# Own rows picked by a scaled selection matrix between key blocks, and the weight pieces after it in a new order

### Which function is being tuned?

```python
x = first_block(...)                                   # 256 x 2048, ends in rms_norm(h, final_g)
# second layer, its input projections
rq, rk, rv, rg, mq, mk, mv, mo, mg, gr, gm = split(_modulate(x, norm1_g, sh1, sc1) @ w_in)   # rms norm, then scale and shift
crq, crk, crv, ..., cmk, ... = split(_modulate(ctx, norm1_g, csh1, csc1) @ w_in)
# mLSTM queries and keys pass a centred convolution over three neighbouring tokens
qk = silu(dwconv_centred(concatenate([q, k]), conv_w))
x = x + gt1 * merge(retention_out(yr, rg), mlstm_out(ym, mo), gr, gm, ...)
x = x + gt2 * peer(_modulate(x, norm2_g, sh2, sc2), ...)   # top 16 experts of 16384 for each of 8 heads
```

### Which lines change?

`pick_rows` no longer reads the normed and turned rows. VectorE scales the selection matrix by each token's norm factor (`picked`, 34 columns: the own 32 and one neighbour on each side, where there were three sets of 32), and TensorE multiplies the unnormed rows with it after 8 context key blocks. The rows are turned in eight steps of two blocks each in three banks, between key blocks and own pieces. Own pieces start ahead of the first key chunk's token blocks: 4 before them, 12 among them, 8 in the second key chunk. Four cells outside the ring are used for early pieces up to the 16th, and key piece 4 of the first chunk is issued behind own piece 12 where it was behind 5. ScalarE and VectorE split key pieces 2 and 3 later, behind the last gate and the norm; the squares, the loads of `pick` and `dist` and their semaphores move with this.

```diff
-        FREE_AT = {2: 8, 3: 9, 4: 10, 5: 11, **{...
+        FREE_AT = {2: 10, 3: 11, 4: 8, 5: 9, 8: 10, 9: 11, 10: 8, 11: 9, 14: 10, 15: 11, **{...
-        CELLS = [6, 7, None, None, None, None, 6, 7] + [4, 5, 6, 7] * (EARLY - 2)
+        CELLS = [6, 7, None, None, None, None, 6, 7, None, None, None, None, 6, 7, None, None, 6, 4, 5, 7, 6, 4, 5, 7]
+        NEAR = OWN + 2
...
-                    if at < 40:
-                        sp.wait_ge(a_normed, DEPTH + 2)
+                    if at < 4:
+                        sp.wait_ge(half_done["pe"], piece_done(DEPTH - 1, SLOTS - 1))
+                    elif at < 6:
+                        sp.wait_ge(x_square, DEPTH + 2)
...
-            KEY_BEFORE = {6: ((0, 3), (1, 0)), 12: ((1, 1),), 16: ((1, 2),), 20: ((1, 3),)}
+            KEY_BEFORE = {13: ((0, 3),), 15: ((1, 0),), 20: ((1, 1),), 22: ((1, 2),), 23: ((1, 3),)}
...
                     def pick_rows():
-                        pe.wait_ge(tile_low, x_tile(8))
-                        pe.wait_ge(own_consts, 48)
+                        pe.wait_ge(a_normed, DEPTH + 2)
...
-                                mm = pe.matmul(ps[:, 4 + k // 4, (k % 4) * 96:(k % 4) * 96 + 96], xs[:, s, k * P:(k + 1) * P],
-                                               pick[:, s].rearrange("p e n -> p (e n)"), start=(s == 0), stop=(s == NT - 1))
+                                mm = pe.matmul(ps[:, 4 + k // 4, (k % 4) * NEAR:(k % 4 + 1) * NEAR], hx_1[:, s, k * P:(k + 1) * P], picked[:, s, :],
+                                               start=(s == 0), stop=(s == NT - 1))
...
-                    turn_rows(0)
+                    for k in range(2 * PIECE_KT):
+                        key_block(k, (2, 3), bank_of)
+                    pick_rows()
+                    key_block(8, (2, 3), bank_of)
+                    key_block(9, (2, 3), bank_of)
+                    for u in range(3):
+                        turn_rows(u)
+                    key_block(10, (2, 3), bank_of)
+                    turn_rows(3)
+                    early_piece(0)
+                    turn_rows(4)
+                    key_block(11, (2, 3), bank_of)
+                    turn_rows(5)
+                    early_piece(1)
+                    turn_rows(6)
                     pe.wait_ge(evac[1], EVAC_END)
                     gate_rows(1, 3)
-                    turn_rows(1)
+                    turn_rows(7)
+                    early_piece(2)
+                    early_piece(3)
...
-                        if k == PIECE_KT - 1:
-                            pick_rows()
-                        elif k == 2 * PIECE_KT - 1:
-                            early_piece(0)
-                            early_piece(1)
-                        elif k == 2 * PIECE_KT + 1:
-                            early_piece(2)
-                        elif k == 3 * PIECE_KT - 1:
-                            early_piece(3)
+                        if k % PIECE_KT < 3:
+                            early_piece(4 + 3 * j + k % PIECE_KT)
+                        if k == 2:
+                            pe.wait_ge(tile_low, x_tile(8))
                             gate_rows(0, 6)
-                            early_piece(4)
-                        elif j == 3:
-                            early_piece(5 + k % PIECE_KT)
...
-                        if k < KT - 1:
-                            early_piece(9 + k)
+                        if k % 2 == 0:
+                            early_piece(4 * PIECE_KT + k // 2)
```

On VectorE, at the end of the first stack:

```diff
+                    use_gate(DEPTH - 1, 3)
+                    split_dve(dve, 0, 1)
                     dve.wait_ge(x_square, DEPTH + 2)
...
+                    for s in range(NT):
+                        near = pick[:, s].rearrange("p e n -> p (e n)")
+                        dve.tensor_scalar(picked[:, s, 1:1 + OWN], near[:, OWN:2 * OWN], x_roots[:, 2 + s:3 + s], None, ALU.mult)
+                        a = dve.tensor_scalar(picked[:, s, 0:NEAR:NEAR - 1], near[:, 0:3 * OWN:3 * OWN - 1], x_roots[:, 2 + s:3 + s], None, ALU.mult)
+                    a.then_inc(a_normed, 1)
                     for half in range(2):
                         ...
+                    split_dve(dve, 0, 2)
```

More of the change, by code:

```diff
@@ L625, in build_program @@
         pick = mask[:, 176:368].rearrange("p (s e n) -> p s e n", s=NT, e=3)
-        xown = z[:, 6144:7680].rearrange("p (k n) -> p k n", k=KT)
+        xown = z[:, 6144:6688].rearrange("p (k n) -> p k n", k=KT)
+        picked = z[:, 6720:6788].rearrange("p (s n) -> p s n", s=NT)
         part_early, part_late = (z[:, c0:c0 + 1024].rearrange("p (a n) -> p a n", a=2) for c0 in (13328, 9728))
@@ L632, in build_program @@
         rq_rows = z[:, 13328:13456]
-        raw_q = act[:, 10240:10624].rearrange("p (b e n) -> p b e n", b=4, e=3)
+        raw_q = act[:, 10240:10376].rearrange("p (b n) -> p b n", b=4)
         mqT = mask[:, 0:128].rearrange("p (h n) -> p h n", h=M_HEADS)
@@ L703, in build_program @@
         FREE_CELLS = [z[:, 0:PIECE], z[:, 7680:7680 + PIECE], z[:, 11280:11280 + PIECE], act[:, 8192:8192 + PIECE], z[:, 4096:4096 + PIECE]]
-        FREE_AT = {2: 8, 3: 9, 4: 10, 5: 11, **{42 + n: 8 + n for n in range(5)}, **{55 + n: 8 + n for n in range(5)}, 68: 10, 69: 12, 70: 11}
+        FREE_AT = {2: 10, 3: 11, 4: 8, 5: 9, 8: 10, 9: 11, 10: 8, 11: 9, 14: 10, 15: 11, **{42 + n: 8 + n for n in range(5)}, **{55 + n: 8 + n for n in range(5)}, 68: 10, 69: 12, 70: 11}
         CYCLE = (0, 1, 4, 5, 6, 7, 2, 3)
-        CELLS = [6, 7, None, None, None, None, 6, 7] + [4, 5, 6, 7] * (EARLY - 2)
+        CELLS = [6, 7, None, None, None, None, 6, 7, None, None, None, None, 6, 7, None, None, 6, 4, 5, 7, 6, 4, 5, 7]
         n_cells = 0
@@ L735, in own_loads, with row_bank @@
             return sum(cell_of(m) == i for m in range(PIECES * len(OWN_CHUNKS)))
+        NEAR = OWN + 2
+        def row_bank(u):
+            return 5 + u % 3
         def own_bank(c):
@@ L821, in build_program @@
         layer_loads = sem("layer_loads")
-        h1_sum = sem("h1_sum")
+        rows_added = sem("rows_added")
         em_full = sem("em_full")
@@ L931, in load_own @@
                         sp.wait_ge(att_made, 1)
-                    elif at >= 55:
+                    elif at >= 55 or at < 40:
                         last = max(m for m in FREE_AT if m < at and FREE_AT[m] == i)
@@ L985, in _ @@
                         pool.wait_ge(at_done, HEADS * (l + 1))
+                        if l + 1 == DEPTH:
+                            pool.dma_start(pick.rearrange("p s e n -> p (s e n)"), t["pick"]).then_inc(consts_p, 16)
                         for e in range(4):
@@ L1016, in _ @@
                     pool.wait_ge(gate_used, 4 * DEPTH)
-                    pool.dma_start(pick.rearrange("p s e n -> p (s e n)"), t["pick"]).then_inc(own_consts, 16)
                     pool.dma_start(trig_own.rearrange("p f n -> p (f n)"), t["trig_own"]).then_inc(own_consts, 16)
@@ L1021, in _ @@
                     pool.wait_ge(keys_read, 4)
-                    pool.dma_start(dist.rearrange("p d i n -> p (d i n)"), t["dist"]).then_inc(own_consts, 16)
-                    pool.wait_ge(consts_p, 16 * 6)
+                    pool.wait_ge(consts_p, 16 * 7)
+                    pool.dma_start(dist.rearrange("p d i n -> p (d i n)"), t["dist"]).then_inc(consts_p, 16)
                     keys_ = rk_rows[:, 0:NT, :].rearrange("p t (h d) -> p t h d", h=R_HEADS)
@@ L1222, in turn_h1 @@
                     def turn_h1(l, n4):
-                        pe.wait_ge(h1_sum, 4 * l + n4 + 1)
+                        pe.wait_ge(rows_added, 4 * l + n4 + 1)
                         if n4:
@@ L1403, in _, with turn_rows @@
                 elif name == "second":
[L1404 to L1418, removed]
+                    def turn_rows(u):
+                        pe.wait_ge(a_normed, DEPTH + 3 + u // 4)
+                        if u < 3:
+                            pe.wait_ge(xo_made, u + 2)
+                        else:
+                            pe.wait_ge(tile_low, x_tile(u - 2))
+                        for j in range(2):
+                            k = 2 * u + j
+                            for s in range(NT):
+                                mm = pe.transpose(ps[:, row_bank(u), j * TOK + s * P:][:, 0:P], xs[:, s, k * P:(k + 1) * P], ident[:, :])
+                        mm.then_inc(tile_full, 1)
                     def gate_rows(c, bank):
@@ L1476, in x_tile_own @@
                     def x_tile_own(k):
-                        return xown[:, k, OWN:2 * OWN]
+                        return xown[:, k, 1:1 + OWN]
                     def query_piece(c, j):
@@ L1551, in early_piece @@
                         if c == 0 and j == 0:
-                            pe.wait_ge(xo_made, 4)
+                            pe.wait_ge(xo_made, 5)
+                        elif c == 1 and j == 0:
+                            pe.wait_ge(tile_low, x_tile(7))
                         if c >= 2 and j == 0:
@@ L1559, in early_piece @@
```

(94 more changed lines are left out.)

8 lines of the change are left out of this document (4 added, 4 removed).

### Where does the old version spend its time?

The page is one execution under the profiler, slowest core; times in us unless marked ns, Lnnn a source line. Parts: engine busy times, 40 slices in busy tenths (PEclk is TensorE's granted clock), DMA queues, the critical chain, the costliest instruction groups (busy, mean ns, idle before and its releaser), DMA issues.

```text
span 1921.2 us, 23776 instructions; the slowest of 8 cores (1913.8 to 1921.2 us)
## 1 busy us (share of the span) xinstructions
PE 1703.1 (89%) x9289; PEld 1215.3 (63%) x9289; DVE 1118.1 (58%) x2035; ACT 700.6 (36%) x1142; POOL 114.9 (6%) x141
## 2 busy tenths in 40 slices
PE   7999999999999999999999999999999855654444
PEld 5777777788877877787778877776784421121111
DVE  5676676575767667667657567972264420055333
ACT  5334535365345433453546444651242100011001
POOL 1000000000000000000000100000100010035230
PEclk9999999999999999999999999999999976556555
DMA  8966466767697797858898998755999999989997
GB/s 244 317 229 236 174 241 240 245 241 258 217 297 278 237 310 230 234 165 237 237 262 237 243 294 290 274 186 187 313 336 338 336 337 335 340 287 337 332 341 269
DMA packets 74400, 515.87 MB, mean 269 GB/s; under 512 B 8512, under 2 KB 8672, under 8 KB 14128
## 3 DMA queue, kind: packets, MB, share of 16 engines
q1 hardware_dynamic: 58976, 421.88, 67.1%
q0 software_dynamic: 15312, 92.46, 15.1%
HBM read 511.95 MB, written 2.36 MB: 268 GB/s over the span
## 4 chain that ended last, share of the span: by engine, by line
PE 69%; DMA 23%; DVE 5%; issue 1%; ACT 1%; SPq 0%; POOL 0%; POOLq 0%; ACTq 0%; DVEq 0%
PE ps L1370 15%; PE ps L1375 15%; PE ps L1371 14%; DMA pool<-in_stream_dram 11%; DMA pool<-in_up_dram,z 8%; PE ps L1468 3%; PE ps L1649 2%; DMA act<-first_layer 2%; PE ps L312 2%; PE ps L356 2%; PE ps L314 1%; PE ps L313 1%; PE ps L1250 1%; PE ps L1112 1%; DMA act<-in_stream_dram 1%; DMA r<-in_b_ada_dram 1%
## 5 line engine op out<-in xcount | busy, mean ns | idle before, releaser
L2333 DVE TENSOR_TENSOR pool_r<-pool,pool_r 128x1024 fp32r<-128x1024 f32 x352 | 414.3, 1220 | 142.4 <-ACT pool_r L1848 139.5
L1848 ACT CAST pool_r<-pool 128x1024 fp32r<-128x1024 f32 x352 | 351.8, 1051 | 275.7 <-DMA pool<-in_stream_dram 252.6
L1370 PE MATMUL ps<-pool_r,h_r 128*128 128x512 f32 x1024 | 415.8, 406 | 6.1 <-DVE z L2360 3.2
L1371 PE MATMUL ps<-pool_r,act_r 128*128 128x512 f32 x960 | 376.9, 393 | 0.0
L1375 PE MATMUL ps<-pool_r,h_r 128*128 128x512 f32 x1024 | 275.9, 391 | 2.6 <-DVE pool_r L2333 2.6
L1370 PEld LDWEIGHTS ps<-pool_r,h_r 128*128 128x128 f32 x1024 | 193.7, 189 | 80.2 <-issue 30.3
L1375 PEld LDWEIGHTS ps<-pool_r,h_r 128*128 128x128 f32 x1024 | 192.7, 188 | 45.2 <-DVE pool_r L2333 3.8
L1371 PEld LDWEIGHTS ps<-pool_r,act_r 128*128 128x128 f32 x960 | 181.7, 189 | 36.7 <-issue 0.7
L373 DVE SCALAR_TENSOR_TENSOR wsmall<-pool,cols,wsmall 128x512 f32<-128x512 f32 x240 | 180.2, 751 | 19.2 <-DMA pool<-in_stream_dram 12.3
L1468 PE MATMUL ps<-pool,z 128*32 128x512 f32 x720 | 121.9, 777 | 45.3 <-DMA pool<-in_stream_dram 42.4
L1371 PE MATMUL ps<-pool_r,z_r 128*128 128x512 f32 x352 | 139.2, 396 | 0.0
(11 more groups left out here) (532 smaller groups left out, 2359.8 us busy)
## 6 DMA issues: line engine op xcount, KB each, us to landing
pool<-in_stream_dram SPq DMA_DIRECT2D x383, 1024.0 KB, 8.2
z<-in_stream_dram SPq DMA_DIRECT2D x13, 1024.0 KB, 17.7
r<-in_w_ple_dram POOLq DMA_DIRECT2D x8, 512.0 KB, 9.4
act<-in_stream_dram SPq DMA_DIRECT2D x4, 1024.0 KB, 19.4
act<-in_w_uq_dram POOLq DMA_DIRECT2D x6, 576.0 KB, 10.3
act<-in_w_ukv_dram POOLq DMA_DIRECT2D x4, 768.0 KB, 11.2
act<-in_x_dram SPq DMA_DIRECT2D x4, 512.0 KB, 7.5
act<-in_x_dram POOLq DMA_DIRECT2D x4, 512.0 KB, 7.2
```

What stands on the lines that cost most here:

```text
L1370: pe.matmul(ps[:, 2 * par + s, :], x_high, high_, start=(k == 0), stop=False)
L1371: pe.matmul(ps[:, 2 * par + s, :], x_low, high_, start=False, stop=False)
L1848: sc.copy(pool_r[:, RAW + w % HIGH, :], pool_f[:, i % RAW, :]).then_inc(half_high, 1)
L2333: dve.tensor_tensor(pool_r[:, i % RAW, :], pool_f[:, i % RAW, :], pool_r[:, RAW + w % HIGH, :], ALU.subtract).then_inc(half_low, 1)
```

### How fast was the old version?

| what | value |
|---|---|
| median of 3 runs | 1932.91 us (1914.1 to 1934.14) |
| span of the profiled execution | 1921.2 us (cores 1913.8 to 1921.2) |
| granted TensorE clock, dies | 0.920 and 0.920 |
| TensorE busy | 1703.1 us (89%) |
| VectorE / ScalarE busy | 1118.1 us (58%) / 700.6 us (36%) |
| read from HBM | 511.95 MB, 268 GB/s over the span |
| chain that ended last | PE 69%, DMA 23%, DVE 5% |

### Did it help?

Change in run time: +0.73%.

The changed kernel took 1943.99 us (median of 20 runs), the kernel before 1933.53 us (median of 20). The ratio is 1.0073 with a 95% interval from 1.0039 to 1.0106: slower by 0.7%, where 1926 us had been forecast. The measured 1943.99 us is also outside the forecast range.

A forecast was written before the change was run, and what follows sets the result against it. TensorE was taken as the limit from 1250 to about 1520 us, then the stream of pieces. About 6 us from the stream and 1 us net from TensorE, 7 us with both, gave 1926 us, range 1909 to 1938 us.

The forecast's parts named there:

- 34 columns instead of 96 save about nothing.: Pick and query products on TensorE: time taken as loading of 128x128 weights, 231 ns per pick product, so fewer columns save about nothing.
- The comparison that the step was drawn from: Pick on TensorE: transposes of 128 columns take about as long as its products, 231 ns each, taken as weight loading.
- TensorE about 1 us earlier: TensorE's net share: waits on the turned rows go, a hold at the fifth key block comes; 1 us earlier.
- The waits on the turned rows that were to go: TensorE's waits on the turned rows, about 3 us, were claimed to disappear.
- the 2 us feared: Fifth key block: the later split of key piece 2 should hold it for about 2 us.
- The stream of weights as the gain, 6 us: DMA stream: own pieces are read while the engines have room, which leaves a gain of about 6 us.
- The bound by which it was worked out: Second key chunk: own piece 25 waits for its twelfth block, near 1391 us, in both kernels, which caps the stream's gain.
- the 8 us counted: Transfers in flight at the twelfth block: 8.8 us to land, some 2 to 3 pieces of 3.1 us, which could be taken away.
- 2 us had been taken off: Twelfth block of the second key chunk: it comes later with more own pieces ahead, losing about 2 us of the stream's gain.
- The limit behind 1527 us is the stream: From 1527.90 to 1706 us the chain is nothing but stream pieces.
- The way to the other side: Reordered VectorE and ScalarE queues hold TensorE some 10 us longer at split, pick and turn, using up the stream's lead; 1937 us.
- its 1937 us: The kernel's time if the reordered VectorE and ScalarE queues hold TensorE by some 10 us more than counted.

### Why was the prediction wrong?

The forecast was 7 us faster; the kernel became 0.73% slower (interval 0.39% to 1.06%). **The main cause is the width of two kinds of matrix product.** The change cut the pick (the products that select a core's own rows) and the query products of the mLSTM from 96 to 34 columns. On every core TensorE's granted clock then fell from 1.00 to 0.50, that is from 2.4 to 1.2 GHz, during either, although the engine was busy for 4.00 of 4.00 us in the windows of the fall. With that cut alone, in the old order of work, the kernel took 1935.48 us against 1925.13 us, a ratio of 1.0064 (1.0024 to 1.0104). With the new order and both kinds of product widened to 102 columns, by reading the moving operand three times over, it ran at 1.0016 (0.9970 to 1.0062) of the kernel before, where the changed kernel on the same chip ran at 1.0099 (1.0056 to 1.0142).

Point by point:

- *"34 columns instead of 96 save about nothing."* Half right, and the step that failed. The time of such a product is indeed that of its 128x128 weights: at full clock the 32 products of the pick took 7.38 us with 96 columns and 7.28 us with 102, and the weight loads of the query products start 112 ns apart (median) with 34, 96 and 102 columns alike. The Trainium skill, "TensorE: Matmul & The Clock Gate", section "LDWEIGHTS (loading the stationary operand)", says that a weight load takes time by its number of columns, about that number divided by 1.2, in ns. The trace agrees for the distance from load to load: 112 ns against 107 by that rule (an estimate from the page's figure); one load by itself lasts 192 ns. The comparison that the step was drawn from, that a transpose takes about as long as a product of the pick, doesn't hold: 16 transposes took 1.91 us, 119 ns each, against 231 ns, since such a product has two weight loads. What failed is that I took "saves nothing" for "costs nothing". The clock was treated as given, and it answers to what the engine is fed. At half clock the loads start 213 ns apart. The fall stretched the pick from 7.38 to 10.95 us on core 7, held the next key products at 0.63 us where they take 0.39, and stretched the query products from 16.0 to 23.2 us in the mean of the cores. Against both kinds wide, on the same chip, the last stream piece came 3.8 us later with only the query products narrow and 4.0 us later with only the pick narrow.
- *TensorE about 1 us earlier.* Wrong sign even at full clock: with 102 columns the first query product came 143.8 us behind the first key block, where it was 142.4 before. The waits on the turned rows that were to go came to 1.7 us before the change, not 3. Small waits on VectorE moved rather than went: 0.4 us at the fifth key block, far less than the 2 us feared, 0.7 us at a turn, 0.6 us at another key block, 1.1 us without a releaser. The remaining part of the 1.4 us isn't accounted for.
- *The stream of weights as the gain, 6 us.* The bound by which it was worked out, that the 25th own piece waits for the twelfth block of the second key chunk in both kernels, was right, and so was the sign of the early lead: 6.1 MB more had been moved 80 us behind the first key block. The size was wrong. Up to that block the second key chunk now asks for so few pieces that the DMA share fell from 0.99 to 0.47 on core 7 between 1350 and 1400 us, and with 102 columns the new order was 1.0 MB behind 140 us after the first key block. The transfers in flight there landed after 6.0 us where they had needed 8.8 us: 2.8 us instead of the 8 us counted. Against that, 2 us had been taken off because the block comes later with more own pieces ahead of it; it came 3.8 us later at full clock (127.7 us behind the first key block against 123.9) and 8.2 us later with the falls (132.1 us in the mean).
- What the order alone is worth at full clock stays open. With 102 columns the last piece came at 442.1, 438.1, 438.7 and 438.5 us in four traces on three chips, against 440.6 us in the one trace of the kernel before, whose chip isn't known. Timed, that kernel ran at 1.0016 (0.9970 to 1.0062) and 1.0068 (0.9987 to 1.0149). The 6 us forecast, a ratio of 0.997, are at the very edge of the first interval and outside the second.
- *The limit behind 1527 us is the stream.* Right: in the chain of waits of the changed kernel, pieces of 22 to 25 us follow each other to the end of the query stage. That is why time lost by TensorE at the seam reached the end: cells came free later. On one chip the changed kernel had moved 2.7 MB less at 420 us than the one with 102 columns (130.0 against 132.7 MB); at some 338 GB/s that is 7.9 us, against the 8.0 us measured.
- *The way to the other side.* It named waits at the split, the pick and the turn, 10 us in all. The size was near, the mechanism wrong: those waits came to 2.8 us, where there had been 2.0 us before. That the time came out near its 1937 us doesn't speak for it.

What isn't accounted for: on one chip the falls are worth 8.0 us in the traces, while the two timed ratios, 1.0099 and 1.0016, are 16 us apart, each with an interval of about 8 us to either side. How late in the pick the clock falls differs from core to core (7.6 to 10.6 us for the same work), which widens the spread that the slowest core pays for; whether that makes up the rest was not measured.

### What carries over to other kernels?

A matrix product bound by the load of its weights has columns to spare, and it can be a mistake to take them away: here 34 columns in place of 96 saved no time and halved the clock for them and for the products right behind. Look at the granted clock in short windows before and behind each changed stretch, and if it fell, widen the products again (here with a stride of zero; the pick took 7.0 us that way and 7.1 us before) before anything else. And when work for the DMA engines is pulled ahead of a gate, count the bytes moved up to the gate and look when the gate itself now opens: here a lead of 6.1 MB ended in idle engines before a gate that came 3.8 us later, and none of it was left behind it.

### What did the runs show of the hardware?

- The granted clock of TensorE fell to 0.50 without any idle time: over 1280 to 1292 us of core 7 the engine and its weight loads were busy nearly throughout (4.00, 4.00, 4.00 of 4.00 us, and 4.00, 4.00, 3.13 for the loads), with fp32 products of 128 rows by 34 columns behind 128x128 weights. With 96 or 102 columns in their place it stayed at 1.00. Behind the pick it rose again among products of 512 columns. The Trainium skill, "TensorE: Matmul & The Clock Gate", section "Part 1: The HAM clock gate", says that a hardware monitor sets the clock to half or full by how busy the engine has been recently. By that, with busy as the profile counts it, the clock should have stayed up; the measurement decides, and here the width of the moving operand mattered too.
- The kernel before has such a fall as well, 172 to 184 us behind the first key block on six of its eight cores, during and behind 16 products of 32 columns (two instructions each). Core 3, its timeline and then two windows:

```profile
1434.36 4.58 PE L1698 MATMUL ps<-mask,z 128*128 128x32 f32 x32
...
1436.00:1440.00 4.00, 4.00 (x27) 3.21 (x30) 2.37 (x7) 1.53 (x2) 0.00 (x0) 0.64 1.05 350
1440.00:1444.00 4.00, 4.00 (x16) 1.49 (x9) 0.34 (x1) 0.00 (x0) 0.00 (x0) 0.51 0.99 340
```

- Where in the products the fall comes isn't fixed: in one execution the query products took from 20.3 to 28.1 us on the eight cores, the same instructions on each.
- Reading a moving operand three times over with a stride of zero cost nothing that could be measured in a product bound by its weights: 7.0 us for the pick from first to last, 7.1 us before, and 16.1 us for the query products, 16.0 us before.
